# A router with its 36 columns stationary, a first gather in four banks, and 50 identity products among the routing

## The diff under test

The router keeps `router_w` (36 columns) stationary and streams 128 tokens; its result has the logits in 36 rows, so ScalarE copies it and TensorE turns it back. The first gather writes to four banks instead of two and goes through set 0 whole before set 1; the first turn takes four banks too. Register loads of TensorE move ahead of the first visit's products. 40 products of the identity with itself (results not read) stand before the wait for `chosen`, and 10 more after the counts. The queue's wait before loading the seventh weight buffer is now for the last turned half of h2 instead of the last logits.

```diff
             def logit_copy(t):
+                act.wait_ge(logitT_done, t + 1)
+                nc.scalar.activation(logitT[:, P * t:P * t + P], PS[0:NR, 4 + t % 2, P * t:P * t + P], ACT.Copy).then_inc(logitT_ok, 1)
...
             def router(t):
                 for k in range(KC):
-                    last = nc.tensor.matmul(PS[:, 4, NR * t:NR * t + NR], h2T[:, k, P * t:P * t + P], router_w[:, k, :],
+                    last = nc.tensor.matmul(PS[0:NR, 4 + t % 2, cols], router_w[:, k, :], h2T[:, k, cols],
                                             start=(k == 0), stop=(k == KC - 1))
-                last.then_inc(logits_done, 1)
+                last.then_inc(logitT_done, 1)
+
+            def turn_logits(t):
+                pe.wait_ge(logitT_ok, t + 1)
+                nc.tensor.transpose(PS[:, 6, NR * t:NR * t + NR], logitT[:, P * t:P * t + P], ident[0:NR, 0:NR]).then_inc(logits_done, 1)
...
             router(0)
+            router(1)
             transpose_h("h2T", 4, 2)
             transpose_h("h2T", 5, 2)
-            router(1)
+            turn_logits(0)
+            turn_logits(1)
+            router(2)
             transpose_h("h2T", 6, 2)
             transpose_h("h2T", 7, 2)
-            router(2)
+            turn_logits(2)
             router(3)
+            turn_logits(3)
 
             pe.wait_ge(consts_ok, 1)
+            for i in range(40):
+                nc.tensor.matmul(PS[:, 0, 0:P], ident[:, :], ident[:, :], start=True, stop=True)
             pe.wait_ge(chosen_ok, 1)
...
             last.then_inc(pos_done, 1)
+            for i in range(10):
+                nc.tensor.matmul(PS[:, 0, 0:P], ident[:, :], ident[:, :], start=True, stop=True)
...
-            pe.wait_ge(pick_ok, 2)
+            pe.wait_ge(pick_ok, 1)
             pe.wait_ge(hi2_ok, NT)
             pe.wait_ge(lo2_ok, NT)
-            gather(0, 0)
-            pe.wait_ge(table_ok, 2)
+            for b in range(2):
+                gather(0, b, first_bank(0, b))
+            pe.wait_ge(table_ok, 1)
             first_peak = pe.value_load(peakJ[:, 0:1], min_val=0, max_val=SEQ)
             with pe.If(first_peak > HALF):
-                gather(1, 0)
-            with pe.Else():
-                pe.sem_inc(rows_done[1], 1)
-            pe.wait_ge(rows_ok[0], 1)
-            gather(0, 1)
-            with pe.If(first_peak > HALF):
-                pe.wait_ge(rows_ok[1], 1)
-                gather(1, 1)
+                pe.wait_ge(pick_ok, 2)
+                for b in range(2):
+                    gather(1, b, first_bank(1, b))
             with pe.Else():
-                pe.sem_inc(rows_done[1], 1)
-            turn_pair_rows(2, first_peak)
+                pe.sem_inc(rows_done[1], 2)
+            first_count = pe.value_load(countJ[:, 0:1], min_val=0, max_val=SEQ)
+            next_peak = pe.value_load(peakJ[:, 1:2], min_val=0, max_val=SEQ)
+            pe.wait_ge(table_ok, 2)
+            pairs = pe.value_load(n_pairs, min_val=NE // 2, max_val=NE // 2 * LEVELS)
             pe.wait_ge(ranked_ok, 1)
             slot_tokens(0)
-            pairs = pe.value_load(n_pairs, min_val=NE // 2, max_val=NE // 2 * LEVELS)
+            for b in range(2):
+                pe.wait_ge(rows_ok[0], 2)
+                pe.wait_ge(rows_ok[1], 1)
+                turn_rows(0, b, first_turn(0, b))
+            with pe.If(first_peak > HALF):
+                pe.wait_ge(rows_ok[1], 2)
+                pe.wait_ge(sort_ready, 1)
+                for b in range(2):
+                    turn_rows(1, b, first_turn(1, b))
...
             def visits(p, odd):
                 for u in range(2):
-                    n = pe.value_load(countJ[:, col_of(p, u)], min_val=0, max_val=SEQ)
-                    peak = pe.value_load(peakJ[:, peak_of(p + 1)], min_val=0, max_val=SEQ)
+                    if first_pair(p) and u == 0:
+                        n, peak = first_count, next_peak
+                    else:
+                        n = pe.value_load(countJ[:, col_of(p, u)], min_val=0, max_val=SEQ)
+                        peak = pe.value_load(peakJ[:, peak_of(p + 1)], min_val=0, max_val=SEQ)
```

More of the change, by code:

```diff
@@ L262, in build @@
         tmp_all = XW[:, 1584:1712]
+        logitT = XW[0:NR, 2432:2944]
+        first_bank = lambda s, b: 2 + s if b == 0 else s
+        first_turn = lambda s, b: 6 - b if s else 2 + b
         gatew = sb("gatew", [P, NT, 2])
@@ L311, in build @@
         hi2_ok, lo2_ok = map(sem, ["hi2_ok", "lo2_ok"])
-        logits_done, gexp_in, gexp_ok, chosen_ok, pos_done, table_ok = map(
-            sem, ["logits_done", "gexp_in", "gexp_ok", "chosen_ok", "pos_done", "table_ok"])
+        logitT_done, logitT_ok, logits_done, gexp_in, gexp_ok, chosen_ok, pos_done, table_ok = map(
+            sem, ["logitT_done", "logitT_ok", "logits_done", "gexp_in", "gexp_ok", "chosen_ok", "pos_done", "table_ok"])
         pick_ok, ranked_ok, idxmm_done, idx_ok, sidx_ok = map(sem, ["pick_ok", "ranked_ok", "idxmm_done", "idx_ok", "sidx_ok"])
@@ L451, in _ @@
                 load_down(1, down_src[1], h)
-            sp.wait_ge(logits_done, NT)
+            sp.wait_ge(job_done, job_of("h2T", 7) + 1)
             sp.wait_ge(hi2_ok, NT)
@@ L822, in split_h2, with logit_copy @@
                 nc.scalar.activation(h2_hi[:, t, :], H[:, t, :], ACT.Copy).then_inc(hi2_ok, 1)
+            def logit_copy(t):
+                act.wait_ge(logitT_done, t + 1)
+                nc.scalar.activation(logitT[:, P * t:P * t + P], PS[0:NR, 4 + t % 2, P * t:P * t + P], ACT.Copy).then_inc(logitT_ok, 1)
             split_h2(0)
@@ L827, in _ @@
                     split_h2(1)
+                    logit_copy(0)
+                    logit_copy(1)
                 job_copy(job_of("h2T", i), half_tile(h2T, i),
@@ L830, in _ @@
             split_h2(2)
+            logit_copy(2)
             split_h2(3)
+            logit_copy(3)
             act.wait_ge(gexp_in, 1)
@@ L839, in _, with rows_of, xgt_of @@
             pairs = act.value_load(n_pairs, min_val=NE // 2, max_val=NE // 2 * LEVELS)
-            def rows_of(s, b, count):
+            def rows_of(s, b, count, bank=None):
+                bank = 2 + s if bank is None else bank
                 act.wait_ge(rows_done[s], count)
-                nc.scalar.activation(xg(s)[:, b, :], PS[:, 2 + s, :], ACT.Copy).then_inc(rows_ok[s], 1)
-            def xgt_of(s, b, count):
+                nc.scalar.activation(xg(s)[:, b, :], PS[:, bank, :], ACT.Copy).then_inc(rows_ok[s], 1)
+            def xgt_of(s, b, count, bank=None):
+                bank = 2 + b if bank is None else bank
                 act.wait_ge(xt2_done[s], count)
                 nc.scalar.activation(pair_xgT[:, 4 * b:4 * b + 4, :, HALF * s:HALF * s + HALF],
-                                     PS[:, 2 + b, :].rearrange("p (c u s) -> p c u s", c=4, u=2), ACT.Copy).then_inc(xgt_ok[s], 1)
+                                     PS[:, bank, :].rearrange("p (c u s) -> p c u s", c=4, u=2), ACT.Copy).then_inc(xgt_ok[s], 1)
             first_peak = act.value_load(peakJ[:, 0:1], min_val=0, max_val=SEQ)
             for b in range(2):
[L854 to L860, removed]
+                rows_of(0, b, b + 1, first_bank(0, b))
             with act.If(first_peak > HALF):
                 for b in range(2):
-                    xgt_of(1, b, b + 1)
+                    rows_of(1, b, b + 1, first_bank(1, b))
+            with act.Else():
+                act.sem_inc(rows_ok[1], 2)
+            for b in range(2):
+                xgt_of(0, b, b + 1, first_turn(0, b))
+            with act.If(first_peak > HALF):
+                for b in range(2):
+                    xgt_of(1, b, b + 1, first_turn(1, b))
             with act.Else():
@@ L1208, in _ @@
             dve.wait_ge(logits_done, NT)
-            link(tt(lg, PS[:, 4, 0:NT * NR].rearrange("p (t c) -> p t c", t=NT),
+            link(tt(lg, PS[:, 6, 0:NT * NR].rearrange("p (t c) -> p t c", t=NT),
                     router_b[:, :].unsqueeze(1).to_broadcast([P, NT, NR]), ALU.add))
@@ L1692, in router @@
             def router(t):
+                cols = slice(P * t, P * t + P)
                 waits_evac(pe, job_of("h2T", 2 * t + 1))
                 for k in range(KC):
-                    last = nc.tensor.matmul(PS[:, 4, NR * t:NR * t + NR], h2T[:, k, P * t:P * t + P], router_w[:, k, :],
+                    last = nc.tensor.matmul(PS[0:NR, 4 + t % 2, cols], router_w[:, k, :], h2T[:, k, cols],
                                             start=(k == 0), stop=(k == KC - 1))
-                last.then_inc(logits_done, 1)
+                last.then_inc(logitT_done, 1)
+            def turn_logits(t):
+                pe.wait_ge(logitT_ok, t + 1)
+                nc.tensor.transpose(PS[:, 6, NR * t:NR * t + NR], logitT[:, P * t:P * t + P], ident[0:NR, 0:NR]).then_inc(logits_done, 1)
             for i in range(4):
@@ L1720, in _, with gather @@
             last.then_inc(pos_done, 1)
-            def gather(s, b):
+            for i in range(10):
```

(16 more changed lines are left out.)

## The computation

```python
def hierarchical_moe(h, w_group, b_group, w_router, b_router, w_gate, w_up, w_down):
    xt = h.reshape(T, D)                                          # 512 x 1024
    g_logits = xt @ w_group + b_group                             # 4 groups
    g_idx = top 1 of g_logits;  g_p = its softmax probability
    e_logits = (xt @ w_router + b_router).reshape(T, 4, 8)        # 8 experts in each group
    top_v, top_i = lax.top_k(e_logits of group g_idx, 2)
    gate = g_p * softmax(top_v), at the two experts chosen, else 0
    for g in range(4):
        for e in range(8):
            hid = silu(xt @ w_gate[g, e]) * (xt @ w_up[g, e])
            y = y + (gate[:, g, e:e + 1] * hid) @ w_down[g, e]    # 1024 -> 512 -> 1024
```

## Where the time went without the edit

| what | value |
|---|---|
| median time | 1028.62 us |
| time of the profiled execution, and its span | 1031.38 us, 1029.7 us |
| TensorE (PE) busy, whole span | 960.9 us (93%) |
| mean granted clock of TensorE | 0.976 of full |
| chain of work that ended last | PE 82%, DVE 9%, ACT 3%, issue 2% |
| 560 to 1000 us (inside the loop over the experts) | PE busy 433.40 of 440 us, share of DMA 0.97, 402 GB/s |
| 495 to 505 us | share of DMA 0.00 and 0.01 in its two halves |
| router's last logits used by VectorE | from 478.64 us on |
| first product of the first expert | starts at 502.64 us |

### Its profile

One profiled execution on the slowest core, in us unless ns is written; L12 is line 12 of the kernel. 1 busy time (PEld: TensorE's weight loads), 2 busy tenths in 40 slices (PEclk: granted clock), 3 DMA queues, 4 the chain that ended last, 5 costly groups with the idle time before them and its releaser, 6 DMA issues.

```text
span 1029.7 us, 15915 instructions
## 1 busy us (share of the span) xinstructions
PE 960.9 (93%) x5116; PEld 600.2 (58%) x5117; DVE 434.0 (42%) x1116; ACT 269.2 (26%) x556; POOL 113.2 (11%) x133
## 2 busy tenths in 40 slices
PE   6989999898899998986899999999999999999986
PEld 6768888566687985776544444444444444444442
DVE  3972132675647426175243433332233332333326
ACT  4432222866541233111211111112111221111110
POOL 0600000300005000344000000000000000000001
PEclk9989999999999999995899999999999999999998
DMA  9643322212112212248069999999999999999935
GB/s 346 233 106 127 119 82 81 73 34 81 61 34 89 99 49 82 53 165 341 28 230 419 419 420 421 422 422 422 421 419 422 423 422 352 414 422 422 423 121 225
DMA packets 55758, 255.90 MB, mean 249 GB/s; under 512 B 9312, under 2 KB 11360, under 8 KB 31136
## 3 DMA queue, kind: packets, MB, share of 16 engines
q1 hardware_dynamic: 49888, 248.60, 60.4%
q0 software_dynamic: 2752, 4.20, 1.2%
q10 hardware_dynamic: 3072, 2.46, 0.8%
HBM read 248.89 MB, written 11.34 MB: 253 GB/s over the span
## 4 chain that ended last, share of the span: by engine, by line
PE 82%; DVE 9%; ACT 3%; issue 2%; POOL 1%; DMA 1%; SPq 0%; ACTq 0%; DVEq 0%; POOLq 0%
PE PS L1789 22%; PE PS L1799 12%; PE PS L1727 8%; PE PS L1427 8%; PE PS L1429 8%; PE PS L1428 7%; PE PS L1534 2%; PE PS L1740 2%; PE PS L1550 2%; DVE w_lo L966 2%; PE PS L1840 1%; PE PS L1649 1%; PE PS L1695 1%; PE PS L1417 1%; PE PS L1791 1%
## 5 line engine op out<-in xcount | busy, mean ns | idle before, releaser
L1791 PE MATMUL PS<-units,Q 128*64 128x512 f32 x560 | 247.6, 596 | 0.0
L1789 PE MATMUL PS<-units,Q 128*64 128x512 f32 x400 | 177.6, 597 | 1.7 <-issue 1.7
L1799 PE MATMUL PS<-units,Q 128*64 128x512 f32 x280 | 126.5, 596 | 5.9 <-DVE Q L1366 5.9
L1801 PE MATMUL PS<-units,Q 128*64 128x512 f32 x280 | 127.0, 598 | 0.0
L1789 PEld LDWEIGHTS PS<-units,Q 128*64 128x64 f32 x400 | 54.9, 138 | 107.9 <-issue 107.8
L1351 DVE TENSOR_TENSOR Q<-lnB,PS 64x256 f32<-64x256 f32 x70 | 26.9, 422 | 140.3 <-ACT lnB L875 140.2
L609 POOL DMA_INDIRECT y_dram<-R,sidx x32 | 29.8, 932 | 485.2 <-DVE sidx L1338 275.6
L875 ACT ACTIVATE lnB<-PS 64x256 f32<-64x256 f32 x70 | 23.1, 381 | 221.0 <-PE PS L1791 221.0
L1791 PEld LDWEIGHTS PS<-units,Q 128*64 128x64 f32 x560 | 76.9, 138 | 0.0
L1799 PEld LDWEIGHTS PS<-units,Q 128*64 128x64 f32 x280 | 35.7, 136 | 68.6 <-issue 66.6
L1427 PE MATMUL PS<-aT_hi,w_hi 128*128 128x512 f32 (+1 forms) x200 | 71.4, 357 | 0.0
(11 more groups left out here) (260 smaller groups left out, 1692.1 us busy)
## 6 DMA issues: line engine op xcount, KB each, us to landing
units<-in_w_up SPq DMA_DIRECT2D x64, 1024.0 KB, 15.8
units<-in_w_down SPq DMA_DIRECT2D x64, 1024.0 KB, 13.4
units<-in_w_gate SPq DMA_DIRECT2D x48, 1024.0 KB, 13.9
H<-in_w_gate SPq DMA_DIRECT2D x16, 1024.0 KB, 14.9
units<-in_w_in SPq DMA_DIRECT2D x4, 2048.0 KB, 8.3
units<-in_xkv SPq DMA_DIRECT2D x3, 2048.0 KB, 14.2
units<-in_w_out SPq DMA_DIRECT2D x2, 2048.0 KB, 7.6
units<-in_xq SPq DMA_DIRECT2D x2, 2048.0 KB, 8.3
```

The costliest lines, as they stand in the source:

```text
L1789: nc.tensor.matmul(PS[0:HALF, s, :], xgT(u)[:, k, slots], gate[:, k, :], start=(k == 0), stop=(k == KC - 1))
L1791: last = nc.tensor.matmul(PS[HALF:P, s, :], xgT(u)[:, k, slots], up_w(u)[:, k, :], start=(k == 0), stop=(k == KC - 1))
L1799: nc.tensor.matmul(PS[0:HALF, 5 + s, :], hidT(u)[:, k, slots], down_w(u)[:, k, 0:512], start=(k == 0), stop=(k == FC - 1))
L1801: last = nc.tensor.matmul(PS[HALF:P, 5 + s, :], hidT(u)[:, k, slots], down_w(u)[:, k, 512:1024], start=(k == 0), stop=(k == FC - 1))
```

## Timing with the edit

Run time stayed within half a per cent, down by 0.42%.

The changed kernel takes 1025.65 us (median of 9 executions, 1023.75 to 1026.28), beside 1029.7 us for the kernel before (9 executions, 1026.98 to 1032.19). The ratio is 0.9958, with a 95% interval of 0.9947 to 0.9969: faster by 0.3% to 0.5%. The profiled execution took 1026.1 us, with a span of 1024.4 us.

A forecast was written before the change was run, and what follows sets the result against it. TensorE was taken to bound the expert loop (433.40 of 440 us busy), weight transfers close behind. Gains of 5.1 us before the first visit and 1.8 us in it gave 1021.7 us; stated 1021.9 us, range 1018.0 to 1027.0.

The forecast's parts named there:

- The forecast of faster: Whole kernel: faster by over 0.3%, chance 0.74; within 0.3% 0.18, slower 0.08.
- The sum of 7 us: Whole kernel: 5.1 us up to the first visit plus 1.8 us within it, some 7 us, giving 1021.7 us.
- The sum up to the first visit: Path before the expert loop: first visit starts near 497.5 instead of 502.64, 5.1 us earlier.
- the last logits at 476.5: End of the router: denser TensorE keeps the clock full, so the last logits come about 2 us earlier.
- the counts at 485.3: After the router: 40 identity products swallow the 2 us, so the counts start at about 485.3, as before.
- the gather at 487.7: After the counts: ten identity products (2.2 us) cover the wait for `picked`; gather starts no earlier than before.
- the breaks behind the gather: Gather to first visit: four banks, no stall between sets and turns, about 1 us; register loads hidden, 1.7 us.
- The 80 records of identity products: Pause before the counts: 40 products, 0.11 us per record at full clock, 8.8 us, more than the 6.5 us pause.
- a clock kept full: Router through first visit: full clock instead of 1.2 GHz saves 2.5 us in the gather, 1.8 us in the first visit.
- the first one: Expert loop: whatever brings the first visit forward should bring the end forward by as much.
- The way to slower: Identity products: clock stays at 1.2 GHz through 80 records, 17.6 us; counts 12 us late, later gains return 7; 1034 us.
- the prediction's middle case: Router and identity products: clock falls in the router, rises within these products, which end near 490; 2 to 3 us gain left.

## Review

### Why the prediction was right, and which of its steps was wrong

**The main cause.** The gain comes from the stretch between the gather and the first expert: put into the kernel before without the new router and without the identity products, the gather in four banks with the earlier start and the register loads out of the way gave 0.9947 (0.9928 to 0.9966) of the time before, 1024.6 us, against 0.9958 (0.9947 to 0.9969), 1025.65 us, for the whole change. (The queue's changed wait was in both; DMA is idle from about 487 us on with either wait, so it is not what brings the first visit forward.) From the router's first product to the last expert's rows it took 527.9 us, the whole change 527.0 and the kernel before 533.0. So 5.1 of the 6.0 us that the change wins in its trace are in that part. The new router and the identity products together add 0.9 us in the trace and nothing that the times can tell. Within that part, the register loads moved alone win 3.4 us in the trace, and the gather with the loads left where they were 4.0 us. The two overlap: they bring the first visit forward by 1.7 and 2.4 us, and either alone also lets the first visit run at full clock, which is worth 1.8 us.

**The time.** 1021.9 us was forecast, with 1018.0 to 1027.0; 1025.65 us was measured. The forecast of faster, and the range, held. The sum of 7 us was too large: 5.3 us lie between the two profiled spans, 4.05 us between the medians, and the latter counts from 1029.7 us, where the forecast counted from 1028.62 us; from 1029.7 us its sum would have given 1022.8 us. The figure stated was also 0.2 us above its own sum.

**The sum up to the first visit was near, with some luck.** Expected were the last logits at 476.5, the counts at 485.3, the gather at 487.7 and the first visit at 497.5; the trace has 476.7, 485.7, 488.4 and 497.8. But 0.45 us of that is code ahead of the change, which ran earlier in this profile. From the router's first product on, the first visit came 4.4 us earlier and not 5.1: the logits won 1.5 us and not 2, and the gather started 1.3 us later than before where 0.15 us was forecast, while the breaks behind the gather gave 3.0 us instead of 2.7. The 80 records of identity products took 9.13 us (8.8 expected) where TensorE had paused for 6.5 us, waiting for VectorE's `chosen`, and swallowed what the router had won: with 28 and 5 products instead of 40 and 10 the gather started 1.5 us sooner. The first visit took 10.4 us instead of 12.2 for its gate and up products, as forecast. By the granted clocks of 0.61 and 0.74 in their microseconds, the low clock of the kernel before lasted from about 465.2 to 492.5, where the prediction read 465.4 to 492.4; nothing hangs on it.

**What carries the full clock was misjudged.** The prediction put 4.3 us of its 7 on a clock kept full by the new router, which streams 128 tokens, and by the identity products behind it: 2.5 in the gather and 1.8 in the first visit. The trace agrees that the gather is faster (7.27 us instead of 9.91), but, counted from the router's first product, it starts 2.4 us later than in the same kernel without the identity products, where the pause is left empty. There it took 10.28 us, somewhat more than half of them at the low clock, and the first visit started only 0.6 us later. So of the 3.0 us that the full clock took off the gather, the later start cost 2.4. The 1.8 us in the first visit needs neither the new router nor the identity products: with the register loads alone moved, nothing else changed, those products took 10.4 us as well. In the kernel before, the clock fell there behind a stretch with two waits for ScalarE's copies and a stall of 1.69 us. With the stall gone and both waits left it stayed at 2.4 GHz, and so it did with a stall of 1.00 us and no waits.

**The step that failed is the first one: that whatever brings the first visit forward brings the end forward by as much.** The loop did carry it: from the router's first product on, 6.2 us were won at the end of the first visit's gate and up products and 6.0 us at the last expert's rows. Behind the loop, TensorE idles for 3.9 us while the rows are written to memory and read back, and its clock falls to 1.2 GHz. The products that combine the rows took 6.45 us there instead of 5.25, since the clock came back 5.5 us after their start and not 3.1, and 1.2 us of the gain was gone. Over the profiles of eight kernels (these two and six variants) their time was 5.14 to 5.41 us in three and 6.10 to 6.79 us in five, with that part of the program the same in all; the kernel before is among the three. The Trainium skill, "TensorE: Matmul & The Clock Gate", section "What's actually happening", says that the number of slow products before the clock rises varies from run to run of one kernel; the profiles here, each of another kernel, agree in that the same products take up to 1.65 us more or less. Whether the changed kernel meets the bad case more often than the kernel before is open: each kernel has a single profile, and the executions of each that ran more than once spread over 2 to 6 us.

**Router and clock.** That the clock falls in the thin router (128 columns stationary, 36 streamed) and holds better in the new one is borne out: with the 36-column router put back into the changed kernel the clock fell at about 464.4 with TensorE busy since 462.2, and the kernel took 1028.36 us, 0.9985 (0.9976 to 0.9995) of before. In that kernel the identity products do harm, as they run at the low clock for part of their 11.12 us, past the pause: the same kernel without them took 1024.6 us, with intervals that don't overlap (0.9928 to 0.9966 and 0.9976 to 0.9995 of before). They pay only behind a router that keeps the clock up, and 50 of them pay next to nothing even there. That the new router always keeps it up is not so: of three profiles with it two kept the clock, but in the one with 28 and 5 identity products it fell at about 470, after 1.9 us without products while TensorE waited for VectorE's copy of h2, and rose again before 474. The changed kernel has the same 1.9 us and kept the clock; why is open.

**The way to slower** (clock low through all 80 records, 1034 us) did not come about, nor did it with the thin router put back. There the prediction's middle case came true: the clock fell in the router and rose in the midst of the identity products, with 2 to 3 us of gain left by the forecast, 2.9 us up to the last rows by the trace and 1.7 us by the medians.

### What to carry to other kernels

Filling a pause of TensorE with products to hold its clock trades time for rate. Put in only as many as end inside the pause, and compare with leaving the pause empty, since the work behind it then starts sooner, though at the low clock; here both came out within 0.6 us. Look first at the breaks themselves (register loads at a loop's head, two banks that force a wait for a copy, a wait for the second of two inputs where the first is enough): taking them out won the time directly and kept the clock up in what followed. And a stretch behind the loop that idles TensorE can give back a fifth of such a gain, so read the end of the chain as well as the place of the change.

### What the runs showed of the hardware

A small operation of VectorE took 1.17 us instead of 0.19. Timeline of the changed kernel, start us and us:

```profile
473.77 4.65 POOL L571 TENSOR_TENSOR h_lo<-H,h_hi 128x1024 fp32r<-128x1024 f32 x2 [6.29 <-ACT h_hi L825]
477.08 0.17 DVE L1230 TENSOR_REDUCE XW<-XW 128x4 f32<-128x16 f32 x1
477.28 1.17 DVE L1231 TENSOR_TENSOR XW<-XW 128x16 f32<-128x16 f32 x1
```

The comparison with two inputs in SBUF (L1231) ends at 478.45, just after GpSimd's operations on 1024 columns do (473.77 + 4.65 = 478.42); the reduction ahead of it, with one input, ran beside GpSimd in its usual 0.17 us. In the kernel without identity products it is the same, 1.17 us to 477.80 beside GpSimd's end at 477.77. Before, the logits came after GpSimd was done, and the operation took 0.19 us. So in these two kernels logits that come earlier run into GpSimd's split of h2, and 1 of the 2 us is lost again; in the changed kernel it is hidden under the identity products. The Trainium skill, "SBUF — State Buffer", section "Terms", says that VectorE and GpSimd share one port pair, that it is held for a whole instruction, and that the one who loses waits in full; the trace agrees, with its 1.17 us.

At full clock the router's records follow one another every 0.11 us with 36 columns stationary and 128 streamed (32 from 462.82 to 466.41 us in the changed kernel), and every 0.11 us the other way about (16 from 463.27 to 465.05 us in the kernel before). The new form is worth nothing per product; what differed with it is how often the clock held: in two of three profiles, and in none of five with the old form.
